# The convolution loops of a hybrid encoder layer: the filter spectrum is copied out of PSUM in two halves with a count for each

**Profile.** How to read it: one execution, slowest core, us unless ns; L and a number is a source line. 1 busy time by engine, 2 the same in 40 slices (tenths; PEclk the granted TensorE clock), 3 DMA queues, 4 the chain that set the end, 5 groups by cost and what they waited for, 6 DMA issues and landing times.

```text
span 1260.1 us, 17093 instructions; the slowest of 8 cores (1244.5 to 1260.1 us)
## 1 busy us (share of the span) xinstructions
PE 1109.1 (88%) x5372; PEld 486.0 (39%) x5372; DVE 516.1 (41%) x776; ACT 597.9 (47%) x873; POOL 141.1 (11%) x136
## 2 busy tenths in 40 slices
PE   4488987877876688778999999999999999999997
PEld 1133444423222223333444444444444444444443
DVE  4889544455534377773333348540200110020011
ACT  5896755555643455432222247783056126405610
POOL 0389710000000000111110100000000000000000
PEclk9999999889889799988999999999999999999999
DMA  8449656645457367549947535663244125224301
GB/s 230 148 93 210 119 171 128 143 112 131 125 136 207 116 170 172 100 128 192 171 67 100 84 132 198 223 226 109 80 154 151 51 86 188 94 73 161 118 17 51
DMA packets 110626, 169.00 MB, mean 134 GB/s; under 512 B 23142, under 2 KB 72520, under 8 KB 109260
## 3 DMA queue, kind: packets, MB, share of 16 engines
q1 hardware_dynamic: 61948, 132.25, 31.6%
q0 software_dynamic: 48592, 35.66, 20.2%
HBM read 159.49 MB, written 54.53 MB: 170 GB/s over the span
## 4 chain that ended last, share of the span: by engine, by line
PE 69%; DVE 10%; issue 8%; ACT 7%; DMA 5%; DVEq 0%; SPq 0%; ACTq 0%; POOL 0%; POOLq 0%
PE ps L892 18%; PE ps L877 17%; DVE arena L1190 6%; PE ps L639 6%; PE ps L840 4%; PE ps L844 4%; PE ps L855 3%; PE ps L830 2%; PE ps L834 2%; ACT arena L1046 2%; ACT arena L921 2%; DMA arena<-w_in 2%; DVE arena L1187 2%; PE ps L750 1%; DMA arena<-fw 1%
## 5 line engine op out<-in xcount | busy, mean ns | idle before, releaser
L877 PE MATMUL ps<-arena 128*128 128x512 bf16 x1024 | 225.4, 379 | 3.3 <-ACT arena L1140 1.9
L892 PE MATMUL ps<-arena 128*128 128x512 bf16 x1024 | 221.7, 379 | 0.0
L1187 DVE TENSOR_TENSOR arena<-ps,arena 128x1024 bf16<-128x1024 f32 (+1 forms) x128 | 122.4, 957 | 187.7 <-ACT arena L921 104.1
L921 ACT ACTIVATE arena<-ps 128x512 bf16<-128x512 f32 (+2 forms) x208 | 131.0, 631 | 140.9 <-PE ps L840 89.4
L1199 DVE RECIPROCAL stats<-stats 128x1 f32<-128x1 f32 (+1 forms) x50 | 8.1, 161 | 390.6 <-ACT stats L921 390.6
L892 PEld LDWEIGHTS ps<-arena 128*128 128x128 bf16 x1024 | 100.2, 98 | 120.8
L877 PEld LDWEIGHTS ps<-arena 128*128 128x128 bf16 x1024 | 99.4, 98 | 122.2 <-issue 5.1
L924 ACT ACTIVATE tabj<-ps 128x1024 bf16<-128x1024 f32 x32 | 32.8, 1024 | 211.2 <-PE ps L892 198.3
L639 PE MATMUL ps<-arena 128*128 128x512 bf16 x384 | 98.4, 405 | 10.4 <-DVE arena L1190 6.4
L921 ACT ACTIVATE ps<-ps 128x512 f32<-128x512 f32 x128 | 74.7, 584 | 47.2 <-PE ps L877 46.8
L481 POOL TENSOR_TENSOR arena<-arena 128x512 f32<-128x512 f32 x64 | 88.0, 1374 | 56.7 <-ACT arena L921 50.3
(11 more groups left out here) (137 smaller groups left out, 1311.0 us busy)
## 6 DMA issues: line engine op xcount, KB each, us to landing
arena<-wff_bf_scratch SPq DMA_DIRECT2D x64, 512.0 KB, 3.5
arena<-x SPq DMA_DIRECT2D x32, 512.0 KB, 15.9
dk<-arena SPq DMA_DIRECT2D x32, 256.0 KB, 3.0
wff_bf_scratch<-w_ff POOLq DMA_DIRECT2D x16, 512.0 KB, 7.2
arena<-dk SPq DMA_DIRECT2D x32, 256.0 KB, 4.8
dz<-arena SPq DMA_DIRECT2D x32, 256.0 KB, 2.5
arena<-dz SPq DMA_DIRECT2D x32, 256.0 KB, 4.3
bd<-arena SPq DMA_DIRECT2D x32, 256.0 KB, 2.4
```

The costliest lines, as they stand in the source:

```text
L877: m = pe.matmul(psb(ff1_bank(tb, f)), w1b[n % 3][:, k, (f % 2) * 128:(f % 2) * 128 + 128], hnT[:, k, tb * 512:(tb + 1) * 512], start=(k == ...
L892: m = pe.matmul(psb(2 * s + half), fT[:, f, q * 128:(q + 1) * 128], wff2[:, f, half * 512:(half + 1) * 512], start=(f == 0), stop=(f == 31))
L921: return ac.activation(out=o, in_=in_, func=func, bias=bias, scale=scale)
L1187: return ve.tensor_tensor(out=o, in0=a, in1=b, op=op)
```

**Starting point.**

| what | value |
|---|---|
| time, lowest of the runs | 1260.44 us |
| profiled execution, its own time | 1261.64 us |
| its span on the slowest core | 1260.1 us |
| busy share of the span: TensorE, ScalarE, VectorE | 88%, 47%, 41% |
| first loop, 257 to 360 us (103.00 us): TensorE, ScalarE, VectorE busy | 82.94, 62.28, 53.72 us |
| second loop, 430 to 527 us (97.00 us): TensorE, ScalarE, VectorE busy | 79.53, 49.58, 73.18 us |
| share of the chain of waits on the copy, L1046 | 2% of the span |

**Computes.**

```python
def bidir_fft_conv(z, h_fwd, h_bwd, skip):      # called twice, once for each order
    kf = jnp.fft.rfft(k, axis=0)                # k: the two-sided filter, from h_fwd and h_bwd
    zf = jnp.fft.rfft(zf32, n=2 * L, axis=1)
    y = jnp.fft.irfft(zf * kf[None], n=2 * L, axis=1)[:, :L]
    return (y + zf32 * skip).astype(z.dtype)

# one layer:
#   y_a = spatial_gating(gelu(p_a)) @ w_out_a          branch A, 128-token chunks
#   y_b = hyena_mixer(p_b)          @ w_out_b          branch B, two bidir_fft_conv
#   h   = x + rmsnorm((sigmoid(g_a) * y_a + sigmoid(g_b) * y_b) @ w_o)
#   out = h + rmsnorm(square(relu(rmsnorm(h) @ w_ff1)) @ w_ff2)
```

**Patch.** The copy of 128x1024 at L1046 becomes two copies of 128x512, one for each bank. The count of finished products (`lp_k`) now rises by one for each bank instead of one for both, and so does the count of finished copies (`lp_ke`). TensorE waits for the copy of bank 0 ahead of the products into bank 0, and for the copy of bank 1 ahead of the product into bank 1. ScalarE waits for `lp_m` (a KS buffer read by VectorE) ahead of both. VectorE waits for both halves, as before, and the load of the next filter rows waits for the same point, counted in the new way.

```diff
@@ load_Ak (DMA queue)
-                wait_past(sp, lp_k, 2 * (m - 3))
+                wait_past(sp, lp_k, 4 * (m - 3))
@@ loop_products (TensorE)
-                wait_past(pe, lp_ke, n)
+                wait_past(pe, lp_ke, 2 * n - 1)
                 pe.matmul(psb(0), FT[:, g, 0:128], Ak[m % 4][:, ab, :], start=True, stop=False)
-                pe.matmul(psb(0), sel[:, o, :], skipHL, start=False, stop=True)
+                pe.matmul(psb(0), sel[:, o, :], skipHL, start=False, stop=True).then_inc(lp_k, 1)
+                wait_past(pe, lp_ke, 2 * n)
                 pe.matmul(psb(1), FT[:, g, 128:256], Ak[m % 4][:, ab, :], start=True, stop=True).then_inc(lp_k, 1)
@@ loop_evict_k (ScalarE)
-                ac.wait_ge(lp_k, n + 1)
                 wait_past(ac, lp_m, n - 1)
-                ac.copy(out=KS[n % 2].rearrange("p a b -> p (a b)"), in_=psp(0)).then_inc(lp_ke, 1)
+                for part in range(2):
+                    ac.wait_ge(lp_k, 2 * n + part + 1)
+                    ac.copy(out=KS[n % 2][:, part, :], in_=psb(part)).then_inc(lp_ke, 1)
@@ loop_product (VectorE)
-                ve.wait_ge(lp_ke, n + 1)
+                ve.wait_ge(lp_ke, 2 * n + 2)
```

**Effect.** Faster: a run takes 0.59% less time than it did.

The kernel with the change took 1253.2 us (median of six runs, lowest 1250.79) beside 1263.74 us for six runs of the kernel before (lowest 1258.94). The ratio is 0.9941, 95% interval 0.9916 to 0.9967: faster by 0.6%, some 7 us, and within 2%. Both medians include disturbed executions; the ratio leaves them out.

The account below looks back on a forecast made before the run. The prediction took the ring of products, copy and multiplication to bound the loops. Half of 7.6 us from TensorE's release plus 3.7 us from earlier copies, less 2.6 us, left about 5 us off 1260.44: 1255.5 us, range 1246 to 1266.

Parts of the forecast that it names:

- the ring of products, copy and multiplication: In both convolution loops, 200 of 1260 us: this cycle bounds them, no engine is saturated; the copy holds some 25 us.
- TensorE no longer waits 7.6 us for the copy: At L701, TensorE's 21 waits for the copy, 7.6 us in all, mostly go; half is taken as gain.
- the early start: First half starts after L702, 0.32 us earlier, where ScalarE idles (48 of 64 times); VectorE gets its operand about 0.15 us earlier.
- the multiplication and bank 4 hold the same steps soon after: In the loops, VectorE's multiplication and shared bank 4 limit what TensorE's release gains: half of up to 7.6 us.
- 25 times 0.15 us: Copies on the chain of waits, 25 of 64 calls at L1046, each give VectorE its operand 0.15 us earlier: 3.7 us gained.
- 16 times 0.16: Where ScalarE comes late, 16 times, two halves give VectorE its operand 0.16 us later: 2.6 us lost.
- The chain's share: The copy at L1046 holds 2% of the chain of waits, some 25 us or 25 of its 64 calls.
- possible true limit: First loop: if ScalarE limits wherever it runs back to back, 64 times 0.16 us, 10 us, is added: 1270 us; no separate chance.

**Why the prediction was right.**

The prediction was 1255.5 us, 5 us less than before, and no difference beyond 2%; the measured change was a ratio of 0.9941, some 7 us less. Direction and size of the total held, the size by luck, as the terms below show. The main cause is shown for the second loop: ScalarE starts to copy the first half one product earlier, so that VectorE's multiplication starts 0.31 us sooner after the first product of a step, and VectorE's copy of bank 4 and TensorE's inverse product behind it start 0.30 and 0.31 us sooner. With that early start alone, TensorE waiting for both halves as before, the second loop took 102.6 us, against 107.5 before and 102.0 with the whole change.

Step by step:

- The prediction said that the ring of products, copy and multiplication bounds the loops, and no engine's load. This held. In the second loop two steps that the copy bound fell from 4.82 to 4.51 us together, and the loop by 5.5 us, with no work taken away.
- It said that TensorE no longer waits 7.6 us for the copy, and took half of it, 3.8 us, as gain. The wait did go, but the term was mis-sized, and it was given the greater part. With the early release alone (TensorE waits for its half, both halves are copied after both products) the second loop gained 2.3 us (105.2), and on top of the early start the release is worth 0.6 us (102.6 to 102.0). The reason given for taking half, that the multiplication and bank 4 hold the same steps soon after, was sound and held for nearly all of it: in the steps shown TensorE came back 0.28 us sooner than with the early start alone (1.74 us for 2.02) and then waited 0.28 us longer for VectorE (1.11 us for 0.83).
- It said that the early start gives 25 times 0.15 us and costs 16 times 0.16, so 1.1 us in all. This is the term that failed most: the early start gave 4.9 us in the second loop alone. One reason is the size of a step's gain. The first half began 0.79 us after a step's first product where the whole copy had begun 1.17 us after it, 0.38 us sooner and not 0.32. And two copies of 0.59 us were reckoned as 1.17 us; a pair took 1.07 to 1.08 in these steps, against 1.01 for the whole copy, so halving costs 0.06 to 0.07 us and not 0.16. That leaves 0.31 us, twice the 0.15 of the prediction. Halves that were neither started nor released early left the second loop at 107.7 us. The Trainium skill, in "ScalarE: Activation LUTs", section "What ACT_TABLE_LOAD costs", says that back-to-back ACTIVATEs overlap by about 93 ns. If that holds for copies too, the pair would take an estimated 1.09 us, and the trace agrees within 0.02 us. The other reason is in the count. The chain's share counts how often the copy itself was the last thing waited for, 25 times. An earlier multiplication also moves what follows it, the copy of bank 4 that TensorE's next inverse product waits for, and the sum had no term for that.
- Nothing was said of TensorE's clock, and it took back a part of what the ring gave in the first loop. At one woven projection the granted clock fell to 0.50 on a core that was at 1.00 there before: eight products took 3.28 us for 1.89. Over 250 to 355 us the granted clock of the eight cores was 0.93 in the mean before and 0.91 with the change. Between cores of equal clock the change gives more than the means show: at 0.92 over the first loop, core 7 took 105.3 us before and 102.4 after. With six extra products in each of five idle places the changed kernel's first loop fell from 103.0 to 99.6 us, and that of the kernel before from 104.9 to 102.1; cores 0 and 5, at 0.97 over the loop in both, took 98.3 and 98.4 us with the change, and 101.9 and 102.1 without. So at equal clock the change gives 2.9 to 3.7 us in the first loop, where it showed 1.9 in the mean. The Trainium skill, in "TensorE: Matmul & The Clock Gate", Part 1, says that the gate sets the clock by how busy the array has been of late; the trace agrees in that less idle time went with fewer falls. What triggers a single fall is not the length of the idle time before it alone: the clock held after 2.04 us in the changed kernel and fell after 1.49 us with the early start alone.
- It named ScalarE as a possible true limit, with 1270 us. This did not happen. ScalarE had 64 instructions more and was busy 598.3 us for 597.9.

So the total came near because errors offset each other: the early start was worth over four times its estimate, the early release much less than was taken for it, and some of the first loop's gain was lost to the clock.

Not settled: the stage between the loops grew from 57.2 to 59.1 us in the mean. It lies between 52.7 and 65.9 us on single cores of all the kernels run, and was 57.3 with the change in the second loop alone; no run isolates it. Nor is it settled why the clock fell in more places with the change than before, or why it fell in more places still with the early release alone (first loop 111.3 us, granted clock 0.82 to 0.88).

**What to carry to other kernels.**

When an engine's copy out of PSUM covers two banks that are filled one after the other, start each half on its own bank's product: the consumer gets its operand nearly one product sooner, and with an idle engine in front the halving costs little (here 0.06 to 0.07 us a pair). Look for the gain first at whoever waits for the whole result, not at the producer who waits for the buffer. And ahead of a stage in which TensorE waits for another engine, ask what its idle time does to the clock of the products behind it; the stage times of each core beside their granted clock show it.

**What the runs showed of the hardware that was not expected.**

- Two ScalarE copies of 128x512 in a row take 1.07 to 1.08 us in most steps, where one alone takes 0.59 and one of 128x1024 takes 1.01.
- At one place of the first loop an idle time of TensorE of 1.98 us was followed by a granted clock of 0.50 with the change, and one of 1.49 us was not before it. Yet with the early start alone the same 1.49 us was followed by the fall, and one of 2.04 us in the changed kernel was not: the length of a single idle time alone does not decide. Some cores of the kernel before fell as well, with granted clocks of 0.90 to 0.92 over the first loop and 2.9 to 5.5 us more than their neighbours' 102.0.
- Work that nobody uses made the kernel faster: 30 extra products in the first loop of the kernel before gave a ratio of 0.9967 (0.9944 to 0.9989).
